# Normalising tokens through the transpose: a diagonal of reciprocal root mean squares as TensorE's operand

**Profile.** The page is one execution under the profiler, slowest core; times in us unless marked ns, Lnnn a source line. Parts: engine busy times, 40 slices in busy tenths (PEclk is TensorE's granted clock), DMA queues, the critical chain, the costliest instruction groups (busy, mean ns, idle before and its releaser), DMA issues.

```text
span 2222.5 us, 30340 instructions
## 1 busy us (share of the span) xinstructions
PE 1916.8 (86%) x11975; PEld 1130.2 (51%) x11975; DVE 717.9 (32%) x1814; ACT 390.2 (18%) x865; POOL 20.6 (1%) x39
## 2 busy tenths in 40 slices
PE   6977897999999997799867998888886977899995
PEld 3434445666666663344435555544443754466652
DVE  2766645111111101760655111110113375432111
ACT  2125521000000001211421110000002122211111
POOL 0000000000000001000000000000000000000000
PEclk7989997999999999899988999999997988899998
DMA  9524404899999999812625999999999436379994
GB/s 295 210 76 118 152 1 154 343 426 428 426 427 426 427 429 370 300 50 73 224 110 197 425 427 426 426 429 426 426 426 332 158 121 257 136 310 423 423 423 155
DMA packets 134560, 656.32 MB, mean 295 GB/s; under 512 B 17625, under 2 KB 23232, under 8 KB 88927
## 3 DMA queue, kind: packets, MB, share of 16 engines
q1 hardware_dynamic: 114848, 621.42, 69.5%
q10 hardware_dynamic: 17342, 25.65, 3.2%
q0 software_dynamic: 2304, 8.39, 1.1%
HBM read 629.22 MB, written 26.21 MB: 295 GB/s over the span
## 4 chain that ended last, share of the span: by engine, by line
PE 54%; DMA 28%; DVE 12%; ACT 3%; issue 2%; SPq 0%; ACTq 0%; POOL 0%; DVEq 0%; POOLq 0%
DMA ring<-in_w_dram 23%; PE PS L1068 9%; PE PS L834 8%; PE PS L1109 6%; PE PS L1044 6%; PE PS L1012 5%; PE PS L1076 4%; DMA ring<-in_w_up_e_dram 3%; PE PS L745 2%; PE PS L1115 2%; PE PS L1209 1%; PE PS L963 1%; DVE mx L1795 1%; PE PS L942 1%; DMA ring<-in_w_mod_dram 1%
## 5 line engine op out<-in xcount | busy, mean ns | idle before, releaser
L1068 PE MATMUL PS<-ring,WK 128*64 128x256 f32 x3968 | 448.7, 381 | 39.4 <-DMA ring<-in_w_dram 36.6
L1068 PEld LDWEIGHTS PS<-ring,WK 128*64 128x64 f32 x3968 | 276.6, 137 | 194.6 <-DMA ring<-in_w_dram 54.6
L2130 DVE TENSOR_TENSOR WK<-PS,WK 128x256 f32<-128x256 f32 x80 | 34.0, 425 | 803.5 <-PE PS L1068 656.9
L1044 PE MATMUL PS<-WK,QT 128*128 128x128 f32 x2048 | 246.6, 281 | 8.3 <-DVE WK L2093 8.3
L1109 PE MATMUL PS<-ring,WK 128*64 128x512 f32 x1008 | 230.9, 600 | 24.8 <-DMA ring<-in_w_dram 22.5
L1044 PEld LDWEIGHTS PS<-WK,QT 128*128 128x128 f32 x2048 | 237.5, 195 | 26.0 <-issue 17.3
L1311 ACT ACTIVATE V<-PS 128x512 f32<-128x512 f32 (+3 forms) x120 | 76.6, 639 | 849.8 <-PE PS L1109 644.2
L834 PE MATMUL PS<-ring,HT 128*128 128x512 f32 x512 | 223.7, 592 | 0.0
L834 PEld LDWEIGHTS PS<-ring,HT 128*128 128x128 f32 x512 | 95.4, 190 | 111.0 <-issue 111.0
L1109 PEld LDWEIGHTS PS<-ring,WK 128*64 128x64 f32 x1008 | 68.9, 137 | 145.9 <-issue 108.9
L2119 DVE COPY WK<-PS 128x1024 f32<-128x1024 f32 x48 | 58.8, 1225 | 197.8 <-PE PS L1044 197.8
(11 more groups left out here) (304 smaller groups left out, 1721.9 us busy)
## 6 DMA issues: line engine op xcount, KB each, us to landing
ring<-in_w_dram SPq DMA_DIRECT2D x187, 2048.0 KB, 23.9
ring<-in_w_mod_dram SPq DMA_DIRECT2D x24, 2048.0 KB, 8.8
ring<-in_w_gate_e_dram SPq DMA_DIRECT2D x30, 1024.0 KB, 14.2
ring<-in_w_up_e_dram SPq DMA_DIRECT2D x30, 1024.0 KB, 16.9
ring<-in_w_down_e_dram SPq DMA_DIRECT2D x15, 2048.0 KB, 19.4
ring<-in_w_ada_dram SPq DMA_DIRECT2D x12, 2048.0 KB, 10.1
ybuf<-V ACTq DMA_DIRECT2D x128, 128.0 KB, 7.5
ring<-in_w_in_c_dram SPq DMA_DIRECT2D x6, 2048.0 KB, 19.1
```

Of the source, the lines that this page charges most:

```text
L1044: ins = pe.matmul(PS[:, B_T + k // 4, (k % 4) * P:(k % 4) * P + P], lhsT=Q4[:, t, k * P:(k + 1) * P], rhs=PICK[:, t, :], start=(t == 0), s ...
L1068: ins = pe.matmul(PS[64 * h:64 * h + 64, B_H1 + g, 0:256], lhsT=XT[:, k, 64 * par:64 * par + 64], rhs=wv[:, k, 256 * h:256 * h + 256], sta ...
```

**Old kernel.**

| | before |
|---|---|
| time, median of 3 runs (lowest, highest) | 2228.66 us (2228.31, 2231.42) |
| profiled execution: its own time, its span | 2224.22 us, 2222.5 us |
| TensorE matmuls, busy | 1916.8 us (86%) |
| VectorE busy | 717.9 us (32%) |
| ScalarE busy | 390.2 us (18%) |
| mean granted TensorE clock | 0.944 of full speed |
| chain that ended last: TensorE, DMA, VectorE | 54%, 28%, 12% of the span |
| scaling, L1732 | 10 operations, median 746 ns |
| transposes, L796 | 80, from 39.7 to 1717.1 us |

**Task.**

```python
def rms_norm(x, g):
    y = x * lax.rsqrt(jnp.mean(x * x, axis=-1, keepdims=True) + EPS)
    return y * g
def modulate(x, g, shift, scale):
    return rms_norm(x, g) * (1 + scale) + shift
...
h_lat = modulate(x, norm_mix[l], sh1, sc1)
h_ctx = modulate(ctx, norm_mix[l], csh1, csc1)
...  # h @ w_in, attention, output projection, gated residual
...  # norm, router, top-2 of 32 experts, gated residual
```

**Change tried.** VectorE scales the 128x128 identity by each chunk's rstd, all chunks first, into four small tiles RD. TensorE then multiplies the raw tokens (as stationary operand) with RD as the moving one, eight times per chunk, in place of the transposes. After the last RD come the parameter columns (in the first stage) and then the modulation of all chunks.

```diff
-        XN = [WK[:, 2048:3072], WK[:, 3072:4096]]
+        RD = [WK[:, 2048 + P * n:2048 + P * n + P] for n in range(4)]
...
                     for k in range(KC):
-                        ins = pe.transpose(PS[:, XT_BANKS[n % 2][k // 4], (k % 4) * P:(k % 4) * P + P],
-                                           XN[n % 2][:, k * P:(k + 1) * P], ident[:, :])
+                        ins = pe.matmul(PS[:, XT_BANKS[n % 2][k // 4], (k % 4) * P:(k % 4) * P + P],
+                                        lhsT=X[:, t, k * P:(k + 1) * P], rhs=RD[n], start=True, stop=True)
                     ins.then_inc(sem("xnT"), 1)
...
                 for n, t in enumerate(chunks):
-                    if n >= 2:
-                        dve.wait_ge(sem("xnT"), NORM_AT[l] + n - 1)
-                    dve.tensor_scalar(XN[n % 2], X[:, t, :], rstd[:, t:t + 1], None, ALU.mult).then_inc(sem("xn_ready"), 1)
-                    if n == 1:
-                        before()
-                    if n:
-                        modulated(n - 1)
-                modulated(len(chunks) - 1)
+                    dve.tensor_scalar(RD[n], ident[:, :], rstd[:, t:t + 1], None, ALU.mult).then_inc(sem("xn_ready"), 1)
+                before()
+                for n in range(len(chunks)):
+                    modulated(n)
```

**Effect.** Run time stayed within half a per cent, up by 0.26%.

| | before | after |
|---|---|---|
| time, median of 12 runs (lowest, highest) | 2227.24 us (2222.57, 2231.42) | 2232.44 us (2227.42, 2239.47) |
| ratio to before, 95% interval | | 1.0026 (1.0016 to 1.0036) |
| profiled execution: its own time, its span | 2224.22, 2222.5 us | 2232.64, 2230.8 us |
| TensorE matmul records, busy | 11975, 1916.8 us | 12055, 1928.0 us |
| VectorE busy | 717.9 us | 712.9 us |

What follows compares the result with a forecast made beforehand. The prediction took TensorE to wait in three stages for VectorE's serial root chain and scaling. Savings of 1.1 + 0.5 + 0.7 = 2.3 us, with TensorE's work unchanged, gave 2226.4 us, range 2223.0 to 2230.0.

Steps and rivals of the forecast that it cites:

- What TensorE does keeps its length: All three stages: matmuls replacing transposes cost TensorE no extra time, 0.115 us each; eight transposes took 1.10 us.
- the second and third stages start about 0.5 us earlier: Before the first matmul of these stages, VectorE does a 128x128 operation instead of a 128x1024 one, saving about 0.5 us.
- The gain of 2.3 us in all: Stages ahead of the projections: 0.7 us saved in the first, 1.1 in the second, 0.5 in the third.
- all of it should reach the end: After each stage TensorE's projection follows at once, so the whole 2.3 us, 0.1%, should show in the kernel's time.
- The way to a slower kernel: Raw-token matmuls load weights 0.06 us slower, for each of 80: 4.6 us lost, 2231.0 us; slower by over 0.2%: 0.05.

**Why the prediction was wrong.**

The main cause of the measured loss: an ordinary f32 matmul of 128x128 goes through TensorE as two passes (records of the profile, 274 ns the shortest), an f32 transpose as one (272 ns). The 80 blocks that are turned ahead of the projections became 160 passes, 80 of them new, in stages where TensorE is on the critical path and starts at its lower clock. With the transposes alone turned into ordinary matmuls, and nothing else changed, the kernel took 2234.01 us against 2226.61.

Most of the price is paid at the low clock. In the second stage the granted clock was 0.50 up to about 907, and the first chunk's 16 passes took 3.77 us (904.32 to 908.09), where eight transposes had taken 1.98. From the start of a stage to VectorE's first modulation behind the turned chunk it took 1.4, 1.3 and 1.4 us longer in the three stages, 4.1 of the 6.2 us by which the stages together grew; in the first and third the granted clock was 0.50 as well, from 41.4 to 43.4 and from 1717.6 to 1723.4. At the full clock the doubled passes cost little in this stage: the chunks behind the first were ready 1.8 and 2.0 us apart (908.09, 909.87, 911.86), and before, the third and fourth had started 1.9 us apart (905.49, 907.43), as VectorE set that pace. No run has a stage that begins at the full clock, so what the change would cost there is not shown.

- **The step that failed** is "What TensorE does keeps its length: 64 f32 matmuls of 128x128 took 7.34 us, 0.115 us each". The 64 are records, not matmuls: the loop behind that profile row is eight column blocks times four token chunks, 32 matmuls, so each took 0.23 us. The transposes' eight records in 1.10 us are eight transposes. The price was off by a factor of two: the second stage's 32 matmuls took 9.29 us. The count was there to be seen before: on any line, records divided by the loop's iterations. With the transposes alone turned into matmuls the ratio was 1.0032, with 160 records instead of 80. With every block transposed twice, and no ordinary matmul, the kernel took 2234.05 us. The number of passes explains the loss, as far as these runs resolve.
- **That the second and third stages start about 0.5 us earlier** was right. TensorE began 0.34 us behind VectorE's first operation in both, instead of 0.80 and 0.81. (The prediction gives 0.75 us for the 0.80.)
- **The gain of 2.3 us in all, from the earlier start and a third chunk that no longer waits for its scaling,** was right for VectorE's part taken alone: with the small diagonals in place but single transposes of the raw tokens, the reciprocal root left out, the three stages together took 18.32 us instead of 20.91, 2.6 us less; the total, 0.9996 (0.9987 to 1.0005), does not resolve it. In the change TensorE needs the time itself, and of that gain something is left only as a smaller loss: turning transposes into matmuls alone lengthens the stages by 8.1 us, the change by 6.2 us (27.15 against 20.91), beside 5.8 us measured in the total.
- **That all of it should reach the end,** since TensorE's projection follows each stage, fits the loss: the 6.2 us of the stages are within the interval of the total, 3.6 to 8.0 us.
- **The way to a slower kernel** that the prediction names, at 2231.0 us, came near in time for another reason, which is luck; anything slower by over 0.2% had a chance of 5%. It blamed weight loads of ordinary matmuls that are 0.06 us slower, 4.6 us for 80 (the product is 4.8). They are slower, 192 against 142 ns in the median, but twice as many transposes cost the same as ordinary matmuls, so that adds nothing that shows. The 0.115 us set against this way was the miscounted price. The range, up to 2230.0 us, was drawn too narrow around a price that one wrong count carried.

The Trainium skill, page FP8 and Floating Point Precision, section TensorE Precision Notes, has true FP32 as "4 passes through PE array". The trace agrees for ordinary matmuls: at the full clock of 2.4 GHz one of 128 columns took 0.22 us (16 records, so eight matmuls, in the 1.78 us from 908.09 to 909.87), some 4.2 cycles a column. The profile shows them as two records, some 2.1 cycles a column each. A transpose is one such record, half of the matmul's cost.

**What to carry to other kernels.**

In this kernel an f32 transpose of 128x128 on TensorE is half the price of an ordinary matmul of the same size. Folding a scale into it as a diagonal doubles TensorE's part, and can be expected to pay only where that part is hidden. Before a matmul's price is read from a profile row, divide the row's count by the iterations of its loop. Work moved onto an engine that has just stood idle is to be priced at the clock it then has: the first chunk's 16 passes took 3.77 us, the second's 1.78 us at the full clock.

**What the runs showed of the hardware.**

The clock rises on transposes alone. In the kernel with every block transposed twice TensorE had only transposes from 906.14 on, and the granted clock went from 0.50 (1.2 GHz) to 1.00 (2.4 GHz) near 912. A row gives the stretch, its length, the busy time and the records of TensorE, its weight loads, VectorE, ScalarE and GpSimd, and then the granted clock:

```profile
906.00:908.00 2.00, 1.86 (x9) 1.86 (x10) 0.75 (x2) 0.00 (x0) 0.00 (x0) 0.50 1.06 391
908.00:910.00 2.00, 2.00 (x11) 2.00 (x10) 0.14 (x1) 0.08 (x1) 0.00 (x0) 0.50 1.04 385
910.00:911.00 1.00, 1.00 (x7) 1.00 (x6) 1.00 (x4) 1.00 (x4) 0.00 (x0) 0.50 1.06 393
911.00:912.00 1.00, 1.00 (x7) 1.00 (x6) 0.88 (x2) 0.42 (x2) 0.00 (x0) 0.51 1.06 391
912.00:913.00 1.00, 1.00 (x11) 1.00 (x10) 0.27 (x1) 0.27 (x1) 0.00 (x0) 1.00 1.06 389
```

With the change, where the second stage is ordinary matmuls from 904.32 on, it rose close to 908:

```profile
907.00:908.00 1.00, 1.00 (x8) 1.00 (x7) 0.00 (x0) 0.00 (x0) 0.00 (x0) 0.57 1.05 387
908.00:909.00 1.00, 1.00 (x11) 1.00 (x10) 0.91 (x3) 0.85 (x3) 0.00 (x0) 1.00 1.05 391
```

In the same execution's third stage, ordinary matmuls without a gap from 1717.61 on, it rose only after 1723.4:

```profile
1722.40:1723.40 1.00, 1.00 (x7) 1.00 (x6) 0.40 (x2) 0.59 (x2) 0.00 (x0) 0.50 1.06 401
1723.40:1724.30 0.90, 0.90 (x7) 0.72 (x6) 0.00 (x0) 0.00 (x0) 0.00 (x0) 0.86 1.06 411
```

So ordinary matmuls have both the early and the late rise: the kind of work alone does not account for the difference, and its cause stays open. The Trainium skill, page TensorE: Matmul & The Clock Gate, section Part 4: PE-mode transpose, says that the full clock "doesn't engage" for transposes; here it did, at 912 in the stage above, so the measurement decides against it for f32. The same page of the Trainium skill, section Terms, calls the transpose mode four times faster for FP32; here the factor was two, one record in place of two of equal length.
